# Second layer's input from GpSimd and transposing DMAs, with x1 finished in halves during attention

### What does this kernel compute?

```
alpha = (2*DEPTH)**0.25                      # DEPTH 2, D 1024, 2048 tokens a core
for layer in range(2):
    shift, scale, gate = split(silu(c) @ ada_w[layer] + ada_b[layer], 3)
    h = x * (1 + scale) + shift
    y = hgrn2_mixer(h) if layer == 0 else swa_mixer(h)
    x = layer_norm(alpha * x + (1 + gate) * y, ln_g[layer], ln_b[layer])

hgrn2_mixer: q, f, i, z from h @ w_in (D x 8192); gated recurrence over 16 heads of 128; rms norm;
             times silu(z); @ w_out (2048 x D)
swa_mixer:   q (2048), k (256), v (256), z (2048) from h @ w_in; 32 query heads on 4 key heads,
             window 128, blocks of 128, a learned sink for each head; times silu(z); @ w_out
```

### What does the change do?

The late modulation is computed for all eight groups with the weights as stationary operand and channels on partitions (`modv`). VectorE folds the first layer norm's weight and bias into layer 1's scale and shift, TensorE transposes the small result once, and it goes through DRAM as rows that are broadcast to all partitions. In the seam the normalised tile is stored without weight and bias; GpSimd multiplies it by the folded scale and adds the folded shift with bf16 output, and two transposing DMAs put it into `hT`. TensorE's transposes and ScalarE's evictions are gone. x1 is made later: in attention steps 4 to 35 each stored tile is loaded again, multiplied by the layer norm's weight and then given its bias, the first 512 columns by VectorE and the others by GpSimd, and stored back.

```diff
+        def pool_h(tt):
+
+            pool.wait_ge(nrm_ok, tt + 1)
+            if tt == 0:
+                pool.wait_ge(ld_ln, 32)
+            if tt >= 1:
+                pool.wait_ge(hb_ok, 2 * tt)
+            pool.tensor_tensor(tH, xin[0][tt % 4], lnp_g[0], ALU.mult).then_inc(ga_ok, 1)
+            pool.wait_ge(ga_ok, tt + 1)
+            if tt >= 2:
+                pool.wait_ge(h_in[tt % 2], 32 * (tt // 2))
+            for half in range(2):
+                hsl = slice(half * 512, half * 512 + 512)
+                pool.tensor_tensor(hb[tt % 2][:, hsl], tH[:, hsl], lnp_b[0][:, hsl], ALU.add).then_inc(hb_ok, 1)
+
+        def pool_norm0():
+            for tt in range(16):
+                pool_h(tt)
+                if 1 <= tt < 5:
+                    pool_w_sw4(wkv, ld_kv, 4, tt - 1)
+                if 5 <= tt < 9:
+                    pool_w_sw4(wq1[0], ld_q1[0], 0, tt - 5)
+                if 9 <= tt < 13:
+                    pool_w_sw4(wz1[0], ld_z1[0], 5, tt - 9)
+
+        def pool_norm1():
+            for tt in range(15):
+                xa = xin[1][tt % 4]
+                pool.wait_ge(nrm_ok, 17 + tt)
                 if tt == 0:
-                    pool.wait_ge(ld_ln, 32 * (L + 1))
-                pool.tensor_tensor(xa, xa, lnp_g[L], ALU.mult).then_inc(lg_ok, 1)
-                pool.wait_ge(lg_ok, i + 1)
-                pool.tensor_tensor(xa, xa, lnp_b[L], ALU.add).then_inc(y_ok, 1)
-                if L == 0 and 1 <= tt < 5:
-                    pool_w_sw4(wkv, ld_kv, 4, tt - 1)
-                if L == 0 and 5 <= tt < 9:
-                    pool_w_sw4(wq1[0], ld_q1[0], 0, tt - 5)
-                if L == 0 and 9 <= tt < 13:
-                    pool_w_sw4(wz1[0], ld_z1[0], 5, tt - 9)
+                    pool.wait_ge(ld_ln, 96)
+                pool.tensor_tensor(xa, xa, lnp_g[1], ALU.mult).then_inc(lg_ok, 1)
+                pool.wait_ge(lg_ok, tt + 1)
+                pool.tensor_tensor(xa, xa, lnp_b[1], ALU.add).then_inc(y_ok, 1)
+
+        def pool_x1(V):
+
+            if not 4 <= V < 36:
+                return
+            k, hsl = (V - 4) // 2, slice(512, 1024)
+            pool.wait_ge(pm1_ok, s_step(V, 1) + 1)
+            if V % 2 == 0:
+                pool.wait_ge(ld_n[k % 3], 16 * (k // 3 + 1))
+                if k == 0:
+                    pool.wait_ge(ld_ln, 64)
+                pool.tensor_tensor(x1s[k % 3][:, hsl], x1s[k % 3][:, hsl], x1g[:, hsl], ALU.mult).then_inc(xg_ok, 1)
+            else:
+                pool.wait_ge(xg_ok, k + 1)
+                pool.tensor_tensor(x1s[k % 3][:, hsl], x1s[k % 3][:, hsl], x1b[:, hsl], ALU.add).then_inc(x1_ok, 1)
...
+                pool_x1(V)
...
+            if U == 48:
+                sp.wait_ge(mr_ok, 1)
+                sp.dma_start(out=out_d[2044:2048, :].rearrange("q (c p) -> (q c) p", p=128), in_=modr).then_inc(st_mod, 16)
+            if U == 52:
+                sp.wait_ge(st_mod, 16)
+                for L in range(2):
+                    sp.dma_start(out=g1p[L][:], in_=out_d[2044 + 3 * L:2045 + 3 * L, :].partition_broadcast(128)).then_inc(ld_gate, 16)
...
-                sp.wait_ge(y_ok, tt + 1)
+                sp.wait_ge(nrm_ok, tt + 1)
+                if tt == 15:
+                    sp.wait_ge(ld_ln, 32)
+                    sp.wait_ge(ld_gate, 32)
                 sp.dma_start(out=out_d[tt * 128:(tt + 1) * 128, :], in_=xin[0][tt % 4]).then_inc(st_x1[tt % 4], 16)
                 if tt >= 1 and tt + 3 < 16:
                     n = tt + 3
-                    sp.wait_ge(tp_ps, tt)
+                    sp.wait_ge(ga_ok, tt)
                     sp.wait_ge(st_x1[(tt - 1) % 4], 16 * ((tt - 1) // 4 + 1))
                     sp.dma_start(out=xin[0][n % 4], in_=x_d[n * 128:(n + 1) * 128, :]).then_inc(ld_x[n % 4], 16)
+                for half in range(2):
+                    sp.wait_ge(hb_ok, 2 * tt + half + 1)
+                    sp.dma_start(out=hT[:, half * 4:half * 4 + 4, tt * 128:(tt + 1) * 128], in_=hb[tt % 2][:, half * 512:half * 512 + 512],
+                                 transpose=True).then_inc(h_in[tt % 2], 16)
 
             for i in range(4):
                 sp.wait_ge(st_x1[i], 64)
             for V in range(64):
                 sp_oT1(V)
+                if V == 1:
+                    sp.wait_ge(kv_ps, 16)
+                    sp.dma_start(out=x1g, in_=lng_d[0:1, :].partition_broadcast(128)).then_inc(ld_ln, 16)
+                    sp.dma_start(out=x1b, in_=lnb_d[0:1, :].partition_broadcast(128)).then_inc(ld_ln, 16)
+                if 6 <= V < 38 and V % 2 == 0:
+                    k = (V - 6) // 2
+                    sp.wait_ge(x1_ok, k + 1)
+                    sp.wait_ge(xd_ok, k + 1)
+                    sp.dma_start(out=out_d[k * 128:(k + 1) * 128, :], in_=x1s[k % 3]).then_inc(st_x1[k % 3], 16)
+                if 1 <= V < 33 and V % 2 == 1:
+                    k = (V - 1) // 2
+                    if k >= 3:
+                        sp.wait_ge(st_x1[k % 3], 64 + 16 * (k // 3))
+                    sp.dma_start(out=x1s[k % 3], in_=out_d[k * 128:(k + 1) * 128, :]).then_inc(ld_n[k % 3], 16)
...
         def pe_late_ada(j):
 
             pe.wait_ge(ld_ada1[j % 4], 64 * (j // 4 + 1))
-            w = ada1[j % 4]
-            if 2 <= j < 6:
-                mm = pe_mod(w, banks[7])
-            else:
-                for dc in range(8):
-                    mm = pe.matmul(banks[7], cbc[:, dc, :], w[:, dc, :], start=(dc == 0), stop=(dc == 7))
-            mm.then_inc(ada_ps, 1)
+            pe_mod(ada1[j % 4], banks[7]).then_inc(ada_ps, 1)
+
+        def pe_mod_rows():
+
+            pe.wait_ge(ld_idf, 32)
+            pe.wait_ge(mg_ok, 1)
+            pe.transpose(banks[7][0:32, 0:128], modv[:, :, :].rearrange("p q c -> p (q c)"), ident_f[:]).then_inc(mt_ps, 1)
...
-        def pe_tp(tt):
-
-            pe.wait_ge(y_ok, tt + 1)
-            if tt >= 2:
-                pe.wait_ge(h1_ok, 8 * (tt - 1))
-            if tt == 0:
-                pe.wait_ge(pm_ok, 64)
-                pe.wait_ge(S_ok, 256)
-                pe.wait_ge(u_ok, 64)
-            for dc in range(8):
-                mm = pe.transpose(banks[4 + (tt % 2) * 2 + dc // 4][:, (dc % 4) * 128:(dc % 4 + 1) * 128],
-                                  xin[0][tt % 4][:, dc * 128:(dc + 1) * 128], ident_f[:])
-            mm.then_inc(tp_ps, 1)
+        def pe_h(tt):
+
+            pe.wait_ge(h_in[tt % 2], 32 * (tt // 2 + 1))
...
-            pe.wait_ge(ld_idf, 16)
             for tt in range(16):
                 pe_out(0, tt)
-                if 3 <= tt < 11:
-                    pe_tp(tt - 3)
-                if 10 <= tt < 15:
-                    pe_tp(tt - 2)
-
-            pe_tp(13)
-            for m in range(4):
-                pe_k(m, m % 2, m // 2)
-            pe_tp(14)
-            for m in range(4, 6):
+            for m in range(6):
...
-        def act_tp(tt):
-            act.wait_ge(tp_ps, tt + 1)
-            if tt == 0:
-                act.wait_ge(mod_ok, 4)
-                act.wait_ge(ada_ok, 8)
-            for dc in range(8):
-                act.activation(hT[:, dc, tt * 128:(tt + 1) * 128], banks[4 + (tt % 2) * 2 + dc // 4][:, (dc % 4) * 128:(dc % 4 + 1) * 128],
-                               AF.Identity, bias=modfm[1][:, 0, dc:dc + 1], scale=modfm[1][:, 1, dc:dc + 1]).then_inc(h1_ok, 1)
...
             dve.wait_ge(ada_ps, j + 1)
-            if 2 <= j < 6:
-                part, nb = (j - 2) // 2, j % 2
-                dve.scalar_tensor_tensor(modfm[1][:, part, nb * 4:nb * 4 + 4], banks[7][:, 0:4], float(part),
-                                         adabT[:, 1, part, nb * 4:nb * 4 + 4], ALU.add, ALU.add).then_inc(ada_ok, 1)
-            else:
-                L, nb = (0 if j < 2 else 1), j % 2
-                dst = g1p[L][:, nb * 512:(nb + 1) * 512]
-                if j == 0:
-                    dve.wait_ge(ld_gate, 32)
-                dve.scalar_tensor_tensor(dst, banks[7], 1.0, dst, ALU.add, ALU.add).then_inc(ada_ok, 1)
+            q, nb = j // 2, j % 2
+            L, part = ((0, 2), (1, 0), (1, 1), (1, 2))[q]
+            dve.scalar_tensor_tensor(modv[:, q, nb * 4:nb * 4 + 4], banks[7][:, 0:4], float(part > 0),
+                                     adabT[:, L, part, nb * 4:nb * 4 + 4], ALU.add, ALU.add).then_inc(ada_ok, 1)
+
+        def dve_mod_ln():
+
+            dve.wait_ge(ada_ok, 8)
+            dve.wait_ge(ld_idf, 32)
+            dve.tensor_tensor(modt[:], modv[:, 2, :], lnT[:, 1, :], ALU.mult).then_inc(mb_ok, 1)
+            dve.wait_ge(mb_ok, 1)
+            dve.tensor_tensor(modv[:, 1, :], modv[:, 1, :], modt[:], ALU.add)
+            dve.tensor_tensor(modv[:, 2, :], modv[:, 2, :], lnT[:, 0, :], ALU.mult).then_inc(mg_ok, 1)
+
+        def dve_mod_rows():
+
+            dve.wait_ge(mt_ps, 1)
+            dve.tensor_copy(modr, banks[7][0:32, 0:128]).then_inc(mr_ok, 1)
...
+        def dve_x1(V):
+
+            if not 4 <= V < 36:
+                return
```

(111 more changed lines are left out.)

### What does the profiler show before the change?

One profiled execution on the slowest core, in us unless ns is written; L12 is line 12 of the kernel. 1 busy time (PEld: TensorE's weight loads), 2 busy tenths in 40 slices (PEclk: granted clock), 3 DMA queues, 4 the chain that ended last, 5 costly groups with the idle time before them and its releaser, 6 DMA issues.

```text
span 1172.9 us, 26784 instructions; the slowest of 8 cores (1165.0 to 1172.9 us)
## 1 busy us (share of the span) xinstructions
PE 1088.7 (93%) x7992; PEld 645.3 (55%) x7992; DVE 816.9 (70%) x1558; ACT 780.6 (67%) x1304; POOL 708.6 (60%) x624
## 2 busy tenths in 40 slices
PE   0387999999999999999999999999999999999995
PEld 0244666767676666776654555644444444444442
DVE  1146888888888888888856667256666666666777
ACT  1268888888888888888844575377676766652221
POOL 2038878888887788877847687123332323226876
PEclk9988999999999999999999999999999999999998
DMA  9955978787775884433466765036764624533553
GB/s 165 232 122 85 140 92 98 93 102 95 96 97 81 92 98 70 71 63 59 61 107 172 196 157 151 19 44 83 89 89 57 84 37 68 83 69 117 163 160 126
DMA packets 140877, 119.74 MB, mean 102 GB/s; under 512 B 109120, under 2 KB 109504, under 8 KB 139712
## 3 DMA queue, kind: packets, MB, share of 16 engines
q0 software_dynamic: 25056, 55.68, 34.4%
q1 hardware_dynamic: 115680, 62.34, 24.3%
HBM read 123.33 MB, written 16.78 MB: 119 GB/s over the span
## 4 chain that ended last, share of the span: by engine, by line
PE 78%; ACT 6%; DMA 5%; DVE 5%; issue 4%; POOL 1%; DVEq 0%; ACTq 0%; POOLq 0%; SPq 0%
PE pair L784 16%; PE pair L641 10%; PE bank L887 10%; PE bank L844 9%; PE pair L612 9%; PE pair L625 9%; DMA sb_oT<-xT 4%; ACT L1059 3%; PE pair L903 3%; DVE sb_arena L1312 3%; PE pair L916 3%; PE bank L684 2%; DMA sb_arena<-sb_arena 1%; PE pair L873 1%; PE pair L768 1%
## 5 line engine op out<-in xcount | busy, mean ns | idle before, releaser
L641 PE MATMUL pair<-sb_arena,sb_hT 128*128 128x256 bf16 x2048 | 235.2, 273 | 1.2 <-ACT sb_arena L1044 1.2
L641 PEld LDWEIGHTS pair<-sb_arena,sb_hT 128*128 128x128 bf16 x2048 | 199.3, 98 | 31.3 <-issue 2.8
L393 POOL TENSOR_TENSOR sb_arena<-sb_arena,sb_den 128x512 f32<-128x512 f32 x64 | 66.3, 1036 | 232.8 <-DVE sb_den L1456 232.8
L784 PE MATMUL pair<-sb_arena,sb_oT 128*128 128x512 bf16 x904 | 197.4, 379 | 0.0
L784 PEld LDWEIGHTS pair<-sb_arena,sb_oT 128*128 128x128 bf16 x904 | 88.4, 98 | 103.7
L1245 DVE TENSOR_TENSOR_SCAN sb_arena<-sb_smask,sb_arena 128x512 f32<-128x512 f32 x64 | 125.1, 1954 | 26.7 <-DMA sb_smask<-smask 11.2
L612 PE MATMUL pair<-sb_hT,sb_arena 128*128 128x512 bf16 x512 | 125.2, 389 | 10.3 <-DVE sb_hT L1227 7.4
L1434 DVE TENSOR_TENSOR sb_arena<-sb_arena 128x1024 bf16<-128x1024 bf16 x124 | 91.2, 735 | 59.9 <-ACT sb_arena L1173 59.9
L625 PE MATMUL pair<-sb_hT,sb_arena 128*128 128x512 bf16 x512 | 124.5, 387 | 4.8 <-DVE sb_arena L1255 4.8
L1173 ACT ACTIVATE sb_arena<-pair 128x1024 bf16<-128x1024 f32 x124 | 120.4, 1021 | 11.4 <-PE pair L903 11.4
L210 POOL TENSOR_TENSOR sb_arena<-sb_arena 128x512 f32<-128x512 f32 x64 | 67.0, 1047 | 100.8 <-DVE sb_arena L1245 100.8
(11 more groups left out here) (127 smaller groups left out, 1973.7 us busy)
## 6 DMA issues: line engine op xcount, KB each, us to landing
out<-sb_arena SPq DMA_DIRECT2D x31, 512.0 KB, 3.7
sb_arena<-sw_w_in POOLq DMA_DIRECT2D x36, 256.0 KB, 5.1
sb_arena<-hg_w_vz POOLq DMA_DIRECT2D x32, 256.0 KB, 4.2
sb_oT<-ada_w POOLq DMA_DIRECT2D x32, 256.0 KB, 5.2
sb_arena<-x SPq DMA_DIRECT2D x16, 512.0 KB, 7.9
sb_arena<-out SPq DMA_DIRECT2D x16, 512.0 KB, 4.9
sb_oT<-xT POOLq DMA_DIRECT2D x3, 2048.0 KB, 24.3
sb_oT<-ada_w POOLq DMA_DIRECT2D x4, 1024.0 KB, 24.2
```

What stands on the lines that cost most here:

```text
L641: mm = pe.matmul(pair23[:, t * 256:(t + 1) * 256], hT[:, dc, (4 * i + t) * 128:(4 * i + t + 1) * 128], wVZ[h % 2][:, dc, :], start=(dc == ...
L784: mm = pe.matmul(banks[(tt % 2) * 2 + nb], oT[:, e, tt * 128:(tt + 1) * 128], w[:, nb * 512:(nb + 1) * 512], start=(e == 0), stop=(e == 15))
```

### How fast was the old version?

| | |
|---|---|
| time, median of 3 runs | 1171.93 us (1171.32 to 1172.53) |
| the profiled execution's own time | 1173.9 us |
| its span | 1172.9 us |

### What was predicted before the run?

TensorE was taken to bound both stretches the change touches. 1171.9 - 20.4 gained + 39 lost in attention = 1190.5 us; it predicted 1190 us, 8 times in 10 between 1164 and 1207.

### What happened to the run time?

New time over old: 1.0414, so slower.

| | us |
|---|---|
| before, median of 10 runs | 1172.09 (1170.50 to 1173.46) |
| after, median of 7 runs | 1219.88 (1216.43 to 1226.96) |
| ratio after to before | 1.0414, 95% interval 1.0392 to 1.0436 |

A forecast was written before the change was run, and what follows sets the result against it.

The forecast's parts named there:

- the size of the loss in attention: Attention blocks 4 to 35: x1 work on VectorE ahead of the mask product costs 37 us plus 2 us, 39 us.
- VectorE's in-order queue stands still for loads issued one attention step ahead: Attention: VectorE waits for each tile's load before the mask product, 3.8 us late; TensorE stalls for its gate and value products.
- The gain of the seam and the modulation: TensorE loses 128 transposes, 16.6 us, and four wide modulation groups become narrow, 3.8 us: 20.4 us gained.
- The first tile: Attention's first x1 tile, which waits for two broadcasts as well: 2 us lost.
- Each other tile: Attention: 2.9 us lost per tile by the chain, 1.7 with a quicker load; 2.4 taken, times 15.5 tiles, 37 us.
- The escape that was named: Attention: loads land in about 2.5 us or slack absorbs the wait, leaving only the gain: 1152 us; faster 0.17.

### Why the prediction had the direction and the cause right and the size wrong

It forecast 1190 us, from 20.4 us gained in the seam and the modulation and 39 us lost in attention. Measured were about 1220 us, outside its range of 1164 to 1207. The step that failed is the size of the loss in attention, 39 us forecast against 61.2 in the trace: the first tile's step makes 11.3 of them and the other tiles about 48. The gain was smaller than forecast as well.

**The main cause: VectorE's in-order queue stands still for loads issued one attention step ahead.** Predicted, and shown. In the changed kernel all 16 multiplications of x1 on VectorE waited for their tile, 61.4 us together, and TensorE waited 41.7 us for the gated output behind them. With a fourth buffer and each tile used two steps later, all operations and loads kept, the kernel took 0.9948 of the time before instead of 1.0414. These waits, with what they did to the clock, were therefore worth 4.66% of the time before, 55 us. That is more than the whole slowdown.

**The gain of the seam and the modulation was forecast at 20.4 us and is 15.5 (12 to 19).** That is what the kernel gained with all work of x1 left out (0.9868 of before). The step was to count the busy time of the removed matmuls as time won: 16.6 us of transposes, and 7.6 less 3.8 us for four modulation groups. For the transposes the trace before shows what was wrong. They come in 16 bursts of eight, and the next matmul starts before the burst's last record ends:

```profile
629.66 1.04 PE L827 MATMUL pair<-sb_ident_f,sb_arena 128*128 128x128 f32 x8
630.53 7.07 PE L784 MATMUL pair<-sb_arena,sb_oT 128*128 128x512 bf16 x32
```

A burst is busy for 1.04 us but holds TensorE for 0.87 us, so 16 of them are worth 14 us. From the first matmul of the output projection to attention's first gate product a core took 149.2 to 149.4 us before and 135.3 to 135.8 after, some 13.5 us less. TensorE is as full there after the change as before: where all matmuls are on record, it is busy for 40.00 of 40 us in both traces. The rest of the difference from 20.4 is within the interval.

**The first tile was forecast at 2 us and cost 8 to 13.** In proportion this step failed most. Its load is issued behind two broadcasts of 512 KB, as the diff shows, and on the slowest core VectorE began 12.0 us after its issue; the step took 15.84 us instead of 4.58 (12.3 to 15.8 on the eight cores). With the broadcasts and the first tile loaded ahead of attention, the ratio fell from 1.0414 to 1.0302, 13 us, and attention in the traces by 9.0 us. With the broadcasts loaded only one step earlier, the wait fell from 8.6 to 12.1 us to 4.1 to 7.1 on six cores, but stayed at 10.4 and 11.5 us on the two slowest, and the time did not change by anything that could be measured (1.0393, 1.0363 to 1.0423). The trace before has such broadcasts landing after 5.0 and 6.1 us; the prediction did not add up the three transfers that stand together.

**Each other tile was forecast at 2.4 us and cost 3.2, 48 us over 15 tiles instead of 37 over 15.5.** The prediction followed a chain from the issue of a step's transposing DMA to the mask product: 1.3 us to the load's issue, 4.9 to its landing and 0.7 for the multiplication, less the 3.1 us that this way takes without a load and 0.9 us that the next step gives back. That gives 2.9, and it was then shaded to 2.4 in the hope of quicker loads. In the changed kernel the issue took 1.4 us and the load, up to the multiplication, 4.6 on average. By the same chain that is 1.4 + 4.6 + 0.7 - 3.1 - 0.9 = 2.7 us, an estimate; 0.5 us are left. The trace shows two things that may make them up. After its waits TensorE ran at the lower of its two levels (1.2 GHz) for a while: the stretch from 760 to 800 us has a granted clock of 0.83, and four score matmuls took 1.03 us instead of 0.60 to 0.61. And the mask product ran up to 1.33 us beside GpSimd instead of 0.68. How the 0.5 us divide between the two was not run and stays open.

**The clock had no term in the forecast.** On a core whose trace has all matmuls, 44.8 of the 60.7 us that attention grew by are idle time of TensorE, and 15.9 are longer busy time at a granted clock of 0.95 instead of 1.00. With all of x1 made by GpSimd TensorE was idle in attention for nearly as long, 36 to 43 us on the eight cores against 40 to 49, but in waits of at most 2.4 us instead of up to 10.7. There its granted clock stayed at 0.99 to 1.00, and attention took 323 to 326 us instead of 344 to 348. No run changes the clock alone, so what it costs by itself is not shown.

**GpSimd's part was left out of the forecast.** It is shown where nothing but the first tile waits for a load. With the fourth buffer the steps took 4.70 to 4.88 us, and without GpSimd's half 4.58, 0.9948 against 0.9889, 7 us. What it costs in the changed kernel, beside the waits, was not measured. With all of x1 on GpSimd and no wait of VectorE for loads the time was still 1192 to 1194 us. There a mask product that starts behind GpSimd's operation of 2.36 us ends 0.56 us after it. The Trainium skill, in "SBUF — State Buffer", section "Who interferes with whom", says that a VectorE instruction with two inputs in SBUF contends with a GpSimd instruction that reads SBUF, that the ports they share are an exclusive lock, and that the order of issue decides which of the two blocks. The trace agrees: 2.70 us for a product that takes 0.68 alone, while VectorE's product with one operand in PSUM took 0.69 us inside a GpSimd operation of 2.35.

**The escape that was named, loads of about 2.5 us, did not come**: on the slowest core none of the 15 tiles behind the first was used within 3.7 us of its load's issue.

### What carries over to other kernels?

A wait placed at the head of an in-order engine's step is passed on to all of that step's other work: 61.4 us of waits cost 55 us here. So count from the event that lets the load be issued, through the issue and every transfer queued ahead of it, to the use, and give it that many steps of distance and buffers. Look at every core before you call a fix useless: the time is the slowest core's, and six others can have gained. When a chain gives a number, forecast by it and don't shade it with a hoped-for transfer time. Don't book the busy time of short matmuls as won when they go; take the distance from their first start to the next matmul's. Long stalls can cost twice: first the wait, then a stretch of TensorE at the lower clock, which many short waits of nearly the same sum did not bring here. Work put on GpSimd is not free beside VectorE's operations on two SBUF inputs: short pieces (1.3 us) cost 7 us in all here, and with all of x1 on GpSimd in long ones (2.4 us) 38 us stayed.

### What did the runs show of the hardware?

- VectorE's bf16 product of two SBUF operands, 0.68 us alone, took 1.32 us beside a GpSimd operation of 512 columns in f32, and 2.70 us beside one of 1024 columns; a product with one operand in PSUM took 0.69 us inside the latter.
- A broadcast of a 4 KB row to 128 partitions, the second of two, took 5.2 us to land on one core and 10.0 us on another in the same run, with weight loads beside it.
- A 512 KB load in attention took 3.7 to 6.6 us from issue to use on the slowest core; right behind the two broadcasts it took 11.8 us to land.
- TensorE's granted clock over attention was 0.94 to 0.95 with 40 to 49 us of idle time in single waits of up to 10.7 us, and 0.99 to 1.00 with 36 to 43 us in waits of at most 2.4 us.
- Eight f32 transposes of 128 columns are 1.04 us of TensorE's busy time, but the next matmul starts 0.87 us after the first of them.
